# Summing 200 of the experts' value rows on TensorE with diagonal weights, gathers issued in pairs

### What does this kernel compute?

```python
eidx = jnp.take_along_axis(cidx, pos, axis=-1)
g = jax.nn.softmax(top, axis=-1)
u = u_tab[eidx]
v = v_tab[eidx]
a = jax.nn.gelu(jnp.einsum('thkd,td->thk', u, xb).astype(F32))
return jnp.einsum('thk,thkd->td', (g * a).astype(v.dtype), v)
```

### What was edited?

Gathers go in pairs, a row for VectorE into an even slot and a row for TensorE into an odd one. While VectorE takes the dots of block 1, TensorE sums the value rows of block 0: ScalarE writes each weight column on the diagonal of a 128 x 128 tile, and TensorE multiplies that by the gathered row in four products of 512 columns, which add up in four banks of PSUM. The last 16 pairs of this kind have the samples' rows for VectorE and value rows of block 1 for TensorE. The other value rows of block 1 are divided, 56 for VectorE and 72 in all for TensorE; at the end of each block the banks are added to mv_n. Finding the experts of block 1 is cut into four parts of two heads. The softmax weights are normalised once a block. The index copy for eight gathers becomes two of four columns each.

```diff
+            def indices(half, i, for_dve, for_pe):
+
+                pool.tensor_copy(IXS[half][:, 0:4], for_dve).then_inc(S("ixs"), 1)
+                pool.tensor_copy(IXS[half][:, 4:8], for_pe).then_inc(S("ixs"), 1)
+                pool.wait_ge(S("ixs"), i * 4 + (SLOTS // NSLOT + 2 * half + 2))
+
+            def pairs(half, tables):
+
+                for j in range(4):
+                    pool.wait_ge(S("peer_used"), use)
+                    pool.reg_add(use, use, 1)
+                    gather(tables[0], half, j, 2 * j)
+                    pool.wait_ge(S("v_used"), v_use)
+                    pool.reg_add(v_use, v_use, 1)
+                    gather(tables[1], half, 4 + j, 2 * j + 1)
+
...
+            for part in range(PARTS):
+                pool.wait_ge(S("tk"), RETRIEVAL[PARTS + part][3] + marks(2)[2])
+                first = 4 * part
+                if part == 0:
+                    indices(0, 0, EIX[1][:, 0:4], EIX[0][:, 0:4])
+                    for j in range(4):
+                        for n in range(2):
+                            pool.wait_ge(S("peer_used"), SLOTS - NSLOT + 2 * j + n + 1)
+                            gather(("peer_u", "peer_v")[n], 0, 4 * n + j, 2 * j + n)
+                    indices(1, 0, EIX[1][:, 4:8], EIX[0][:, 4:8])
+                    pool.reg_add(use, use, NSLOT)
+                    pairs(1, ("peer_u", "peer_v"))
+                    first = 1
+                with pool.Fori(first, 4 * part + 4) as i:
+                    for half in range(2):
+                        c = bass.ds(i * 8 + 4 * half, 4)
+                        indices(half, i, EIX[1][:, c], EIX[0][:, c])
+                        pairs(half, ("peer_u", "peer_v"))
+
+            pool.wait_ge(S("ex_dve"), 7)
+            for n, table in enumerate(("peer_u", "peer_v")):
+                for half in range(2):
+                    i, c = SLOTS // 8 + n, N_DVE + 8 * n + 4 * half
+                    indices(half, i, EXS[:, 4 * half:4 * half + 4], EIX[1][:, c:c + 4])
+                    pairs(half, (table, "peer_v"))
+            with pool.Fori(PAIRS // 8, ALL // 8) as i:
+                for half in range(2):
+                    c = 4 * half - PAIRS
+                    indices(half, i, EIX[1][:, bass.ds(i * 8 + c, 4)], EIX[1][:, bass.ds(i * 8 + (c + SLOTS - N_DVE), 4)])
+                    pairs(half, ("peer_v", "peer_v"))
 
...
+                for j in range(4):
+                    k = 2 * j
+                    dve.wait_ge(S(f"slot{k}"), i * 16 + landed_pair(k))
+                    dve.scalar_tensor_tensor(out=SLOT[k], in0=SLOT[k], scalar=1.0, in1=XN[1], op0=ALU.mult, op1=ALU.mult,
+                                             accum_out=ACTV[:, bass.ds(i * 4 + j, 1)]).then_inc(S("peer_used"), 1)
+
+        def dve_paired_sums(dve, lo, hi):
+
+            with dve.Fori(lo, hi) as i:
+                for j in range(4):
+                    k = 2 * j
+                    dve.wait_ge(S(f"slot{k}"), i * 16 + (landed_pair(k) + 4 * PAIRS))
+                    dve.wait_ge(S("peer_used"), i * 4 + (SUMS_S + j))
+                    dve.scalar_tensor_tensor(out=HN[1], in0=SLOT[k], scalar=WGT[1][:, bass.ds(i * 4 + j, 1)],
+                                             in1=HN[1], op0=ALU.mult, op1=ALU.add).then_inc(S("peer_used"), 1)
+
+        def act_diagonals(act, blk, lo, hi, col):
+
+            with act.Fori(lo, hi) as i:
+                for j in range(4):
+                    act.wait_ge(S("v_used"), i * 4 + (j - 3))
+                    act.activation(DIAG[j], ident, ACT.Copy, scale=WGT[blk][:, bass.ds(i * 4 + (j + col), 1)])\
+                        .then_inc(S("dg"), 1)
+
+        def act_first_diagonals(act):
+            act.wait_ge(S("wgt"), 1)
+            for j in range(4):
+                act.activation(DIAG[j], ident, ACT.Copy, scale=WGT[0][:, j:j + 1]).then_inc(S("dg"), 1)
+
+        def pe_weighted(pe, i, j, b0, start=False, stop=False):
+
+            k = 2 * j + 1
+            pe.wait_ge(S(f"slot{k}"), i * 16 + landed_pair(k))
+            pe.wait_ge(S("dg"), i * 4 + (j + 1))
+            for q in range(4):
+                mm = pe.matmul(bank[b0 + q][:, :], lhsT=DIAG[j], rhs=SLOT[k][:, q * 512:(q + 1) * 512], start=start, stop=stop)
+            mm.then_inc(S("v_used"), 1)
+
+        def pe_weighted_loop(pe, b0, lo, hi):
+            with pe.Fori(lo, hi) as i:
+                for j in range(4):
+                    pe_weighted(pe, i, j, b0)
+
+        def pe_sums0(pe):
+            pe.wait_ge(S("sco_act"), 12)
+            for j in range(4):
+                pe_weighted(pe, 0, j, 0, start=(j == 0))
+            pe_weighted_loop(pe, 0, 1, 26)
+            pe_samples_experts(pe)
+            pe_weighted_loop(pe, 0, 26, SLOTS // 4 - 1)
+            for j in range(4):
+                pe_weighted(pe, SLOTS // 4 - 1, j, 0, stop=(j == 3))
+
+        def pe_sums1(pe):
+            first, last = SLOTS // 4, ALL // 4 - 1
+            pe.wait_ge(S("ex_dve"), 7)
+            for j in range(4):
+                pe_weighted(pe, first, j, 4, start=(j == 0))
+            pe_weighted_loop(pe, 4, first + 1, PAIRS // 4 + 1)
+            pe_samples_sums(pe)
+            pe_weighted_loop(pe, 4, PAIRS // 4 + 1, last)
+            for j in range(4):
+                pe_weighted(pe, last, j, 4, stop=(j == 3))
+
+        def dve_add_sums(dve, blk):
+
+            dve.wait_ge(S("v_used"), (SLOTS, ALL)[blk])
+            if blk:
+                dve.wait_ge(S("peer_used"), SUMS_S + N_DVE)
+            for q in range(4):
+                c = slice(q * 512, (q + 1) * 512)
+                dve.tensor_tensor(HN[blk][:, c], HN[blk][:, c], bank[4 * blk + q][:, :], ALU.add).then_inc(S("v_out"), 1)
 
...
-            pe_samples_experts(pe)
-            pe_samples_sums(pe)
+            pe_sums0(pe)
+            pe_sums1(pe)
 
...
-            dve_dots(dve, 0, 2, 6)
+            dve_dots(dve, 2, 6)
+            dve_weights(dve, 0)
             dve_keys(dve, PARTS)
-            dve_dots(dve, 0, 6, 10)
+            dve_dots(dve, 6, 10)
             dve_candidates(dve, PARTS)
-            dve_dots(dve, 0, 10, 13)
+            dve_dots(dve, 10, 13)
             dve_experts(dve, PARTS)
-            dve_dots(dve, 0, 13, 16)
+            dve_dots(dve, 13, 16)
             dve_gelu(dve, 0)
-            dve_sums(dve, 0, 0, 4)
-            dve_keys(dve, PARTS + 1)
-            dve_sums(dve, 0, 4, 8)
-            dve_candidates(dve, PARTS + 1)
-            dve_sums(dve, 0, 8, 12)
-            dve_experts(dve, PARTS + 1)
+
+            at = 0
+            for part in range(1, PARTS):
+                dve_paired_dots(dve, at, at + 2)
+                dve_keys(dve, PARTS + part)
+                dve_paired_dots(dve, at + 2, at + 4)
+                dve_candidates(dve, PARTS + part)
+                dve_paired_dots(dve, at + 4, at + 6)
+                dve_experts(dve, PARTS + part)
+                at += 6
+            dve_paired_dots(dve, 18, 20)
+            dve_keys(dve, LAST)
+            dve_paired_dots(dve, 20, 23)
+            dve_candidates(dve, LAST)
+            dve_paired_dots(dve, 23, 25)
+            dve_experts(dve, LAST)
+            dve_weights(dve, 1)
+            dve_weights(dve, 2)
+            dve_paired_dots(dve, 25, 28)
             dve_samples_experts(dve)
-            dve_sums(dve, 0, 12, 16)
+            dve_paired_dots(dve, 28, SLOTS // 4)
+            dve_gelu(dve, 1)
             dve_samples_dots(dve)
-            dve_final(dve, 0)
+            dve_add_sums(dve, 0)
             dve_gelu(dve, 2)
             dve_samples_sums(dve)
-            dve_dots(dve, 1, 0, 8)
+            dve_final(dve, 0)
+            dve_paired_sums(dve, 0, 2)
+            dve_samples_out(dve)
+            dve_paired_sums(dve, 2, 4)
             dve_final(dve, 2)
-            dve_dots(dve, 1, 8, 16)
-            dve_gelu(dve, 1)
-            dve_sums(dve, 1, 0, 16)
+            dve_paired_sums(dve, 4, N_DVE // 4)
+            dve_add_sums(dve, 1)
             dve_final(dve, 1)
 
```

More of the change, by code:

```diff
@@ L1567, in marks @@
         def marks(heads):
-            return 10 * heads, 15 * heads + 3, 15 * heads + 16, 15 * heads + 19
-        RETRIEVAL = [(0, 2 * q, 2 * q + 2, q * marks(2)[3], h_t[:, 512 + q % 2 * 512:1024 + q % 2 * 512], h_t[:, 1536:2048])
+            return 10 * heads, 15 * heads + 3, 15 * heads + 16
+        RETRIEVAL = [(0, 2 * q, 2 * q + 2, q * marks(2)[2], h_t[:, 512 + q % 2 * 512:1024 + q % 2 * 512], h_t[:, 1536:2048])
                      for q in range(PARTS)]
-        for _blk in (1, 2):
-            RETRIEVAL.append((_blk, 0, PH, PARTS * marks(2)[3] + (_blk - 1) * marks(PH)[3], x_t[:, 0:D], x_t[:, D:2 * D]))
-        SECOND, THIRD = RETRIEVAL[PARTS][3], RETRIEVAL[PARTS + 1][3]
+        for _q in range(PARTS):
+            RETRIEVAL.append((1, 2 * _q, 2 * _q + 2, (PARTS + _q) * marks(2)[2], x_t[:, _q * 512:(_q + 1) * 512],
+                              x_t[:, 2 * D:2 * D + 512]))
+        LAST = 2 * PARTS
```

(145 more changed lines are left out.)

2 lines of the change are left out of this document (1 added, 1 removed).

### What did one profiled run look like?

The page is one execution under the profiler, slowest core; times in us unless marked ns, Lnnn a source line. Parts: engine busy times, 40 slices in busy tenths (PEclk is TensorE's granted clock), DMA queues, the critical chain, the costliest instruction groups (busy, mean ns, idle before and its releaser), DMA issues.

```text
span 2896.9 us, 19315 instructions
## 1 busy us (share of the span) xinstructions
PE 1325.8 (46%) x5913; PEld 1008.8 (35%) x5913; DVE 1865.8 (64%) x2673; ACT 216.5 (7%) x539; POOL 1475.1 (51%) x989
## 2 busy tenths in 40 slices
PE   8999998778899999999500000000000000000000
PEld 7886776545587862888400000000000000000000
DVE  4105556476111041135999998999988888888887
ACT  1001111133100010020000000000000000000000
POOL 2005666360200000001487668668688888888885
PEclk9999998778899999999755555555555555555555
DMA  8434322231334448436698889889898989999997
GB/s 326 145 107 167 112 96 114 87 93 59 116 138 148 151 162 324 152 131 260 256 416 359 367 344 389 343 332 376 321 392 355 377 358 376 380 384 394 355 391 311
DMA packets 107284, 757.87 MB, mean 262 GB/s; under 512 B 12952, under 2 KB 12984, under 8 KB 17800
## 3 DMA queue, kind: packets, MB, share of 16 engines
q0 software_dynamic: 82720, 582.35, 50.9%
q1 hardware_dynamic: 24496, 174.66, 16.7%
HBM read 748.67 MB, written 12.48 MB: 263 GB/s over the span
## 4 chain that ended last, share of the span: by engine, by line
PE 40%; DVE 23%; POOL 16%; issue 11%; DMA 8%; ACT 1%; DVEq 0%; POOLq 0%; SPq 0%; ACTq 0%
PE bank L335 14%; DVE sb_mv_n L1933 9%; POOL sb_ring L1864 6%; PE bank L324 5%; POOL sb_m_t L1864 4%; PE bank L670 4%; PE bank L663 4%; POOL sb_mk_t L1864 4%; DMA sb_mk_t<-in_peer_u,sb_z_t 2%; PE bank L1357 2%; DVE sb_ring L1924 2%; DMA sb_ring<-in_peer_v,sb_z_t 2%; DMA sb_ring<-in_peer_u,sb_z_t 1%; DVE sb_m_t L1924 1%; POOL sb_z_t L1883 1%
## 5 line engine op out<-in xcount | busy, mean ns | idle before, releaser
L1864 POOL DMA_INDIRECT sb_ring<-in_peer_v,sb_z_t x132 | 285.6, 2164 | 100.2 <-DVE sb_mv_n L1933 44.7
L1933 DVE SCALAR_TENSOR_TENSOR sb_mv_n<-sb_ring,sb_h_t,sb_mv_n 128x2048 f32<-128x2048 f32 x128 | 301.6, 2356 | 51.6 <-DMA sb_ring<-in_peer_v,sb_z_t 36.9
L1864 POOL DMA_INDIRECT sb_ring<-in_peer_u,sb_z_t x124 | 264.2, 2131 | 118.7 <-DVE sb_ring L1924 66.8
L1924 DVE SCALAR_TENSOR_TENSOR sb_ring<-sb_ring,sb_y_t 128x2048 f32<-128x2048 f32 x120 | 271.4, 2291 | 37.2 <-DMA sb_ring<-in_peer_u,sb_z_t 35.6
L1825 PE MATMUL bank<-sb_h_t,sb_con 8*128 8x128 f32 x2 | 0.8, 482 | 599.8 <-DVE sb_h_t L1801 599.8
L335 PE MATMUL bank<-sb_x_t,sb_ring 128*128 128x264 f32 x1024 | 228.2, 387 | 0.0
L1870 POOL COPY sb_z_t<-sb_z_t 128x8 int32<-128x8 int32 x6 | 4.7, 788 | 429.4 <-DVE sb_z_t L1793 427.4
L1825 PEld LDWEIGHTS bank<-sb_h_t,sb_con 8*128 8x128 f32 x2 | 0.5, 305 | 600.1 <-issue 600.1
L335 PEld LDWEIGHTS bank<-sb_x_t,sb_ring 128*128 128x128 f32 x1024 | 195.1, 191 | 32.7
L1864 POOL DMA_INDIRECT sb_m_t<-in_peer_u,sb_z_t x70 | 147.4, 2106 | 55.1 <-DVE sb_m_t L1916 35.0
L335 PE MATMUL bank<-sb_y_t,sb_ring 128*128 128x264 f32 x768 | 171.2, 387 | 0.0
(11 more groups left out here) (414 smaller groups left out, 2915.7 us busy)
## 6 DMA issues: line engine op xcount, KB each, us to landing
sb_ring<-in_w_z SPq DMA_DIRECT2D x28, 1024.0 KB, 4.8
sb_ring<-in_w_xk SPq DMA_DIRECT2D x16, 1024.0 KB, 4.8
sb_ring<-in_w_xv SPq DMA_DIRECT2D x16, 1024.0 KB, 5.2
sb_ring<-in_w_out SPq DMA_DIRECT2D x16, 1024.0 KB, 4.7
sb_ring<-in_w_xq SPq DMA_DIRECT2D x16, 1024.0 KB, 4.7
sb_ring<-in_mem_k SPq DMA_DIRECT2D x16, 1024.0 KB, 4.8
sb_ring<-in_mem_v SPq DMA_DIRECT2D x16, 1024.0 KB, 6.4
sb_ring<-in_w_xo SPq DMA_DIRECT2D x16, 1024.0 KB, 4.8
```

The costliest lines, as they stand in the source:

```text
L1864: pool.indirect_dma_start(SLOT[slot], None, A[table], bass.IndirectOffsetOnAxis(IXS[half][:, k:k + 1], 0))\
L1924: dve.scalar_tensor_tensor(out=SLOT[k], in0=SLOT[k], scalar=1.0, in1=XN[blk], op0=ALU.mult, op1=ALU.mult, accum_out=ACTV[:, bass.ds(i * NS ...
L1933: dve.scalar_tensor_tensor(out=HN[blk], in0=SLOT[k], scalar=WGT[blk][:, bass.ds(i * NSLOT + k, 1)], in1=HN[blk], op0=ALU.mult, op1=ALU.add ...
```

### How long did it take before?

| what | value |
|---|---|
| median of 3 runs | 2887.74 us (2885.38 to 2895.26) |
| span of the profiled execution | 2896.9 us |
| VectorE busy | 1865.8 us (64%) |
| TensorE busy | 1325.8 us (46%) |
| GpSimd busy | 1475.1 us (51%) |
| ScalarE busy | 216.5 us (7%) |
| bytes moved by DMA | 757.87 MB |

### Did it help?

Faster: a run takes 5.3% less time than it did.

The kernel after takes 2735.22 us (median of 4 runs, 2730.46 to 2737.1) against 2886.56 us before in the same comparison: a ratio of 0.947, 95% interval 0.945 to 0.949, 151 us less. The prediction had 2815 us and a range that began at 2765: the direction held, the size was half of what came.

What follows compares the result with a forecast made beforehand. The prediction took VectorE to pace block 0, GpSimd and the DMA engines block 1. Running 502 gathers at 2.70 to 2.75 us would save 55 to 80 us, the second copy mostly hidden: 2815 us, between 2765 and 2885.

Steps and rivals of the forecast that it cites:

- The pace of the stream: From 1450 us on: gathers, 2.86 us in the mean, would run at the undisturbed part's pace of 2.70 to 2.75 us.
- the 55 to 80 us of the prediction's sum: From 1450 us on: the stretch of 502 gathers would take 1355 to 1380 us, 55 to 80 us less.
- GpSimd is held by the queue: In the gather stream: GpSimd instructions lengthen when DMA engines are full, 2.12 us at share 0.96 against 1.64 at 0.84.
- Most of the 470 us taken off VectorE: 200 of 264 weighted sums, 2.36 us each, leave VectorE; most of that time would bound nothing afterwards.
- The second index copy at 0.18 us a gather: Per eight gathers, two index copies instead of one: 72 us over some 400 gathers if GpSimd bounds, mostly hidden.
- VectorE bounds block 0: While block 0 is summed, VectorE sets the pace: 0.93 busy between 2000 and 2100 us, DMA engines 0.84.
- TensorE keeps up: Value-row products cost 5.9 us at the low clock against 5.4 us a gather pair, little over half at full clock.

### Why was the prediction wrong in size?

From 1450 us on both kernels are a stream of some 500 gathers of GpSimd, each of which brings 128 rows (1 MB); in the kernel before it serves one half of the prompt's tokens (block 0) and then the other (block 1). The 151 us have two causes, about equal in size by the traces:

- In block 1 of the kernel before, each gather and each index copy of GpSimd had to wait for the VectorE instruction under way, because that instruction read two operands from SBUF. The gather took 2.23 us where it needs 0.94, and the stream kept VectorE's pace. The prediction took that pace for the best there is. This cause is shown by a run: with nothing changed in the kernel before but the dots of block 1 reading one operand from PSUM, the gather fell from 2.23 to 0.94 us, the index copy from 1.45 to 0.20 us, the stream reached 427 GB/s there, and the kernel took 2836 us instead of 2887.
- In block 0 VectorE had more to do (dots, sums, finding the experts) than the gathers took, and the slots, the buffers for the rows, came free too late. The prediction had this part. It is read from the traces and not isolated by a run.

The change frees VectorE of 200 of its sums and cuts the finding of block 1's experts into four parts. GpSimd gets through in the gaps, and the stream runs at 427 GB/s or 2.46 us a gather, the most that it reached in any run.

The Trainium skill has the rule behind the first cause in "SBUF — State Buffer", section "Who interferes with whom": a VectorE instruction with two SBUF inputs contends with a GpSimd instruction that reads SBUF. The runs agree: with the second operand in SBUF the copy took 1.45 us, with it in PSUM 0.20. The same section of the Trainium skill infers, for `tensor_tensor`, that descriptor generation needs the pair's write interface and so is not held by it. Here the indirect gather was held (2.23 against 0.94 us). It reads its row numbers from SBUF, as the copy does, and no run separates this reading from the generating of descriptors, so the runs neither confirm nor refute that inference.

Step by step:

1. **The pace of the stream: the step that failed.** The prediction took 2.70 to 2.75 us a gather, read in block 1 of the kernel before, as the pace that nothing disturbs. (The one row of block 1 that it showed, 376 GB/s, gives 2.79; the two stretches behind it, 382 and 391 GB/s, give 2.75 and 2.68.) There GpSimd waited for no slot and the DMA share was 0.96, and I read that as a full queue. It was VectorE's pace: eight gathers and one copy, one in each VectorE period of 2.44 us, make 9/8 x 2.44 = 2.75. Without the index copies the kernel before ran most of block 1 at 427 to 428 GB/s and took 2822 us, 65 us less. At 2.46 us, what is left of the stream's mean of 2.86 us a gather is not 0.11 to 0.16 us, the 55 to 80 us of the prediction's sum, but 0.40 us, 201 us over 502 gathers; the two profiled executions differ by 168 us. The trace of before held the sign, 415 GB/s at a share of 1.01, 2.53 us a gather:

```profile
1450.00:1520.00 70.00, 0.00 (x0) 0.00 (x0) 69.55 (x110) 0.00 (x0) 57.26 (x34) 0.50 1.01 415
```

2. **"GpSimd is held by the queue": wrong.** The argument was that its instructions were longer where the DMA engines were fuller (2.12 against 1.64 us). Both fit what VectorE was running: 142 instructions, many of them short, in the 100 us where GpSimd's were shorter, and 73 in the other 100. With the DMA engines fuller still, at 427 GB/s, the gather of a value row took 1.08 us in the kernel after.
3. **Most of the 470 us taken off VectorE "bounds nothing afterwards": wrong.** Such VectorE instructions hold GpSimd even where VectorE isn't the limit. With VectorE filled up again by an unused operation ahead of each of block 1's dots, 2.28 us long in both cases, the time was 2758 us when that operation read one operand and 2793 us when it read two. Occupancy alone gave back 23 us, the second operand 35 more.
4. **The second index copy at 0.18 us a gather, mostly hidden: it cost nothing, but for another reason.** The copy needs 0.18 to 0.20 us undisturbed; the rest of its 1.43 us was waiting for VectorE. Two copies now cost 0.83 us together. In the kernel before the copies were not hidden: without them it took 65 us less.
5. **VectorE bounds block 0: right, and worth what the prediction gave to the whole.** In the kernel before:

```profile
1600.00:2200.00 600.00, 7.05 (x12) 1.80 (x12) 557.20 (x574) 15.33 (x20) 450.91 (x228) 0.50 0.88 352
2200.00:2800.00 600.00, 0.00 (x0) 0.00 (x0) 507.38 (x340) 0.31 (x1) 518.93 (x244) 0.50 0.96 380
```

352 GB/s against 427 make 600 x (1 - 352/427) = 105 us in block 0 and the samples behind it. The waits on VectorE's operands have little part in them: without the index copies this stretch ran at 360 GB/s. The kernel after loses some 28 us of that again between 2100 and 2300 us, where its rate is 335 and 398, so 77 are left. The same sum for block 1, at 380 GB/s, gives 66, what the first cause was worth: 143 of the 168 us. In block 0 the kernel before has six stops of GpSimd for a slot, 13 to 16 us each and 88 us in all, while VectorE finds the experts of block 1 (three) and of the samples (three). The kernel after has three, 44.7 us, and in its trace they are the samples': VectorE is on their rows each time. So a part of this gain is not TensorE's. The first 128 gathers, which bring block 0's key rows while TensorE is idle in both kernels, took 396 us before and 360 after; there the change mainly takes three of the four parts of the finding out of the way. How the rest of block 0's gain divides between the finding and the sums, no run isolated.
6. **TensorE keeps up: right.** The sum of a value row takes 3.70 us per pair of gathers, 2 x 2.46 = 4.9 us; at 0.75 busy the granted clock stayed between 0.94 and 1.00 of 2.4 GHz in the full stretches but one, the 0.89 of the samples' gap.

### What carries over to other kernels?

An engine that waits for nothing in the profile can still be held inside its instructions: compare the mean duration of one and the same instruction across stretches and ask what its neighbour was running. A DMA rate is the limit only if no other stretch of the same trace moves more. Where GpSimd issues gathers or copies, count VectorE's operands in SBUF: one of them in PSUM, or the work on another engine, can be worth more than the VectorE time saved.

### What did the runs show of the hardware?

- An indirect gather of 128 rows takes GpSimd 0.94 us beside a VectorE instruction with one SBUF operand. If one with two is under way, it ends 0.8 us after that one's end (2.2 us in the mean), or, where such instructions follow each other without a pause, after the last of them (15.53 us for seven). A copy of 128x8 integers takes 0.20 and 1.45 us.
- VectorE itself is not slower for the second operand in SBUF: 2.29 us for the dot either way.
- One core's gathers of 8 KB rows run at 427 to 428 GB/s at most, in each of the five kernels that reach a DMA share of 1.01 for 100 us.
